# Split-weight products of a block issued by kind, the low weights waited for at the last third

**Profiler page.** How to read it: one execution, slowest core, us unless ns; L and a number is a source line. 1 busy time by engine, 2 the same in 40 slices (tenths; PEclk the granted TensorE clock), 3 DMA queues, 4 the chain that set the end, 5 groups by cost and what they waited for, 6 DMA issues and landing times.

```text
span 2151.0 us, 31960 instructions
## 1 busy us (share of the span) xinstructions
PE 2087.0 (97%) x12604; PEld 1784.4 (83%) x12605; DVE 1734.9 (81%) x1995; ACT 1260.7 (59%) x1272; POOL 47.9 (2%) x83
## 2 busy tenths in 40 slices
PE   8999999998999999999999999999999999999996
PEld 7889996877789979799988878888888888888885
DVE  7758887796688878778788778988888888888886
ACT  5654444632354455753345777777677777777774
POOL 0000001000000000000000000000000000000000
PEclk9999999998799999999999999999999999999998
DMA  7358861201377644387864349898989898989894
GB/s 258 128 189 281 298 232 63 105 21 41 130 262 262 251 158 160 115 301 296 298 251 143 126 184 361 332 363 326 357 329 365 325 368 321 366 327 355 346 360 178
DMA packets 79070, 534.09 MB, mean 248 GB/s; under 512 B 11648, under 2 KB 13056, under 8 KB 15216
## 3 DMA queue, kind: packets, MB, share of 16 engines
q1 hardware_dynamic: 71440, 481.04, 60.0%
q0 software_dynamic: 7376, 51.25, 6.5%
q10 hardware_dynamic: 144, 0.26, 0.0%
HBM read 531.47 MB, written 1.05 MB: 248 GB/s over the span
## 4 chain that ended last, share of the span: by engine, by line
PE 86%; DVE 7%; ACT 3%; DMA 2%; issue 1%; SPq 0%; DVEq 0%; ACTq 0%
PE bank L735 25%; PE bank L2771 23%; PE bank L766 12%; PE bank L2814 11%; PE bank L746 3%; DMA ring<-in_experts 1%; PE bank L2742 1%; PE bank L409 1%; DVE weights_lo L2267 1%; PE bank L2789 1%; DVE weights_lo L373 1%; ACT weights_hi L365 1%; ACT weights_hi L2261 1%; DVE AT L2096 1%; DVE S L2095 1%
## 5 line engine op out<-in xcount | busy, mean ns | idle before, releaser
L2267 DVE TENSOR_TENSOR weights_lo<-ring,weights_hi 128x2048 fp32r<-128x2048 f32 x289 | 657.8, 2283 | 100.2 <-ACT weights_hi L2261 97.2
L2261 ACT CAST weights_hi<-ring 128x2048 fp32r<-128x2048 f32 x288 | 550.6, 1915 | 160.3 <-PE bank L2771 60.7
L735 PE MATMUL bank<-acts_hi,weights_hi 128*128 128x256 f32 x1600 | 458.1, 286 | 8.2 <-DVE acts_lo L395 4.3
L373 DVE TENSOR_TENSOR weights_lo<-ring,weights_hi 128x2048 fp32r<-128x2048 f32 x162 | 370.3, 2290 | 111.6 <-ACT weights_hi L365 110.1
L365 ACT CAST weights_hi<-ring 128x2048 fp32r<-128x2048 f32 x162 | 308.9, 1909 | 251.0 <-PE bank L735 224.2
L735 PE MATMUL bank<-acts_hi,weights_lo 128*128 128x256 f32 x1600 | 452.1, 283 | 0.0
L735 PE MATMUL bank<-acts_lo,weights_hi 128*128 128x256 f32 x1600 | 450.7, 282 | 0.0
L735 PEld LDWEIGHTS bank<-acts_hi,weights_hi 128*128 128x128 f32 x1600 | 302.0, 189 | 17.5 <-issue 12.9
L2771 PE MATMUL bank<-weights_hi,xg_hi 128*128 128x512 f32 x768 | 308.4, 402 | 1.0 <-DVE xg_lo L2890 0.4
L735 PEld LDWEIGHTS bank<-acts_lo,weights_hi 128*128 128x128 f32 x1600 | 302.2, 189 | 2.7 <-issue 1.4
L2771 PE MATMUL bank<-weights_hi,xg_lo 128*128 128x512 f32 x768 | 303.7, 395 | 0.0
(11 more groups left out here) (467 smaller groups left out, 2743.7 us busy)
## 6 DMA issues: line engine op xcount, KB each, us to landing
ring<-in_experts SPq DMA_DIRECT2D x288, 1024.0 KB, 5.4
ring<-in_dense SPq DMA_DIRECT2D x162, 1024.0 KB, 4.9
ada<-in_ada POOLq DMA_DIRECT2D x48, 1024.0 KB, 5.1
silu_c<-in_c SPq DMA_DIRECT2D x3, 512.0 KB, 6.2
resid<-in_x SPq DMA_DIRECT2D x1, 1024.0 KB, 6.7
out<-resid SPq DMA_DIRECT2D x2, 512.0 KB, 2.6
cst<-in_consts SPq DMA_DIRECT2D x1, 649.5 KB, 9.9
kh<-in_rwkv_g SPq DMA_DIRECT2D x1, 512.0 KB, 7.1
```

Of the source, the lines that this page charges most:

```text
L373: nc.vector.tensor_tensor(split[1][:, n % SPLITS, :], ring[:, n % RING, :], split[0][:, n % SPLITS, :].bitcast(F32), ALU.subtract).then_in ...
L735: ins = nc.tensor.matmul(bank[:, f * T:(f + 1) * T], split[w][:, m % SPLITS, k * 256 + f * P:k * 256 + (f + 1) * P], acts[x][:, k, :], sta ...
L2261: nc.scalar.copy(split[0][:, (moe_first + j) % SPLITS, :], ring[:, slot, :]).then_inc(hi_ready, 1)
L2267: ins = nc.vector.tensor_tensor(split[1][:, at, lo:hi], ring[:, (moe_first + j) % RING, lo:hi], split[0][:, at, lo:hi].bitcast(F32), ALU.s ...
```

**Timings so far.**

- median of 3 runs: 2150.48 us (2148.81 to 2155.33)
- profiled execution: 2152.8 us
- its span on the core: 2151.0 us, mean granted TensorE clock 0.981
- PE busy / PEld busy: 2087.0 us (97%) / 1784.4 us (83%)
- DVE busy / ACT busy: 1734.9 us (81%) / 1260.7 us (59%)
- moved from HBM: 531.47 MB, 248 GB/s over the span

**Reference program.**

```python
# first block, two layers
h = h + moba_attention(rms_norm(h, norm_mix[0]), attn_w_qkv, attn_w_o, cos, sin)
h = h + conv_ffn(rms_norm(h, norm_ffn[0]), ffn_w_gate[0], ffn_w_up[0], ...)
h = h + rwkv7_time_mix(rms_norm(h, norm_mix[1]), ...)
h = h + conv_ffn(rms_norm(h, norm_ffn[1]), ffn_w_gate[1], ffn_w_up[1], ...)
x = rms_norm(h, norm_final)
# second block, two layers: lru beside differential attention, then a feed-forward part
x = x + g1 * (concat([lru, att]) @ w_out[l])
f = swiglu(h, wg, wu, wd)                       # l = 0
f = sum over 8 experts of gate[e] * swiglu(h, wg[e], wu[e], wd[e])   # l = 1
x = x + g2 * f
return rmsnorm(x, final_g)
```

**Modification.** The kinds of products become the outer choice, and k the inner one, in all five places. Where weights are moving, a second list puts both kinds with high weights first. Ahead of a block PE waits for `hi_ready` alone; ahead of the kind with low weights, which now comes last, it waits for `taken`, once in a block (in `to_features` in the first half alone, in the last block of a projection in the first quarter). The wait for at_lo in `to_features` stands in the first kind (w + x == 0) of the first half. Numbers of matmuls, weight loads, transfers and copies stay.

```diff
-        def landed(pe, m):
+        def high_landed(pe, m):
+            pe.wait_ge(hi_ready, m + 1)
+
+        def low_landed(pe, m):
             pe.wait_ge(taken, m + 1)
...
         PARTS = ((0, 0), (0, 1), (1, 0))
+        LOW_WEIGHTS_LAST = ((0, 0), (1, 0), (0, 1))
...
         def to_features(pe, m, bank, no=None):
-            landed(pe, m)
+            high_landed(pe, m)
             for f in range(2):
-                for k in range(KT):
-                    if no is not None and f == 0 and k % 2 == 0:
-                        pe.wait_ge(at_lo, 4 * no + k // 2 + 1)
-                    for w, x in PARTS:
+                for w, x in PARTS:
+                    if f == 0 and w == 1:
+                        low_landed(pe, m)
+                    for k in range(KT):
+                        if no is not None and f == 0 and w + x == 0 and k % 2 == 0:
+                            pe.wait_ge(at_lo, 4 * no + k // 2 + 1)
                         ins = nc.tensor.matmul(bank[:, f * T:(f + 1) * T],
...
         def to_tokens(pe, m, bank):
-            landed(pe, m)
+            high_landed(pe, m)
             for t in range(TT):
-                for k in range(KT):
-                    for x, w in PARTS:
+                for x, w in LOW_WEIGHTS_LAST:
+                    if t == 0 and w == 1:
+                        low_landed(pe, m)
+                    for k in range(KT):
...
         def project(pe, m, c, count, src, tile=None):
-            landed(pe, m)
+            high_landed(pe, m)
...
             if last:
-                steps = [(f, t, x, w, h) for t in range(TT) for h in range(2) for f in range(2) for x, w in PARTS]
+                steps = [(f, t, x, w, h) for t in range(TT) for h in range(2) for x, w in LOW_WEIGHTS_LAST for f in range(2)]
             else:
-                steps = [(f, t, x, w, h) for f in range(2) for t in range(TT) for x, w in PARTS for h in range(2)]
+                steps = [(f, t, x, w, h) for x, w in LOW_WEIGHTS_LAST for f in range(2) for t in range(TT) for h in range(2)]
             for n, (f, t, x, w, h) in enumerate(steps):
+                if n == (4 if last else 16):
+                    low_landed(pe, m)
...
-            def arrival(eng, n, key):
+            def high_arrival(eng, n, key):
+                eng.wait_ge(hi_ready, n * EXPERT_BLOCKS + (moe_first + first_use[key] + 1))
+
+            def low_arrival(eng, n, key):
                 eng.wait_ge(taken, n * EXPERT_BLOCKS + (moe_first + first_use[key] + 1))
...
-                        arrival(pe, n, (name, c, half))
+                        high_arrival(pe, n, (name, c, half))
                         slot = slot_of[name, c, half]
-                        for k in range(4):
-                            for x, w in PARTS:
+                        for x, w in LOW_WEIGHTS_LAST:
+                            if w:
+                                low_arrival(pe, n, (name, c, half))
+                            for k in range(4):
...
-                            arrival(pe, n, ("down", c, half))
+                            high_arrival(pe, n, ("down", c, half))
                             slot = slot_of["down", c, half]
-                            for f in range(2):
-                                q = 2 * half + f
-                                for x, w in PARTS:
+                            for x, w in LOW_WEIGHTS_LAST:
+                                if w:
+                                    low_arrival(pe, n, ("down", c, half))
+                                for f in range(2):
+                                    q = 2 * half + f
                                     for b in range(2):
```

More of the change, by code:

```diff
@@ L740, in to_tokens @@
         def to_tokens(pe, m, bank):
-            landed(pe, m)
+            high_landed(pe, m)
             for t in range(TT):
-                for k in range(KT):
-                    for x, w in PARTS:
+                for x, w in LOW_WEIGHTS_LAST:
+                    if t == 0 and w == 1:
+                        low_landed(pe, m)
+                    for k in range(KT):
                         ins = nc.tensor.matmul(bank[:, t * 256:(t + 1) * 256], acts[x][:, k, t * P:(t + 1) * P],
                                                split[w][:, m % SPLITS, k * 256:(k + 1) * 256],
-                                               start=(k == 0 and w + x == 0), stop=(k == KT - 1 and x == 1))
+                                               start=(k == 0 and w + x == 0), stop=(k == KT - 1 and w == 1))
             ins.then_inc(used, 1)
@@ L768, in project @@
                                        start=(c == 0 and f == 0 and w + x == 0),
-                                       stop=(last and f == 1 and x == 1))
+                                       stop=(last and f == 1 and w == 1))
                 if last and n in (5, 11, 17):
@@ L2766, in up @@
                             pe.wait_ge(m_xlo, n * 2 + (half + 1))
[L2767 removed]
+                        high_arrival(pe, n, (name, c, half))
                         slot = slot_of[name, c, half]
[L2769 to L2770 removed]
+                        for x, w in LOW_WEIGHTS_LAST:
+                            if w:
+                                low_arrival(pe, n, (name, c, half))
+                            for k in range(4):
                                 ins = nc.tensor.matmul(bank[:], xp[x][:, 4 * half + k, :], split[w][:, slot, k * 512:(k + 1) * 512],
                                                        start=(half == 0 and k == 0 and w + x == 0),
[L2773 removed]
+                                                       stop=(half == 1 and k == 3 and w == 1))
                         ins.then_inc(used, 1)
@@ L2816, in pe_pass @@
                                                                start=(c == 0 and q == 0 and w + x == 0),
-                                                               stop=(c == CH - 1 and q == 3 and x == 1))
+                                                               stop=(c == CH - 1 and q == 3 and w == 1))
                             ins.then_inc(used, 1)
```

**Predicted.** TensorE, busy 2087.0 of 2151.0 us and 86% of the chain, was taken as the bound. Terms -2.1 + 0 + 0 + 10.1 + 1.6 = +9.6 us on the median 2150.5 gave 2160.1 us, range 2152 to 2168.

**Outcome.** Change in run time: +0.59%.

The change takes 2162.80 us (median of 6 runs, 2159.59 to 2166.16). The kernel before, run beside it on the same chip, takes 2149.97 us (6 runs, 2148.81 to 2155.33). The ratio is 1.0059, with a 95% interval from 1.0049 to 1.0069: slower by 0.59%, some 12.7 us. The forecast was 2160.1 us in a range of 2152 to 2168, slower with a chance of 0.74. The profiled execution took 2164.4 us, so 1.6 above the median.

What follows compares the result with a forecast made beforehand.

Steps and rivals of the forecast that it cites:

- High weights first: Blocks, clearest in the expert stage, stop standing still for their low weights: -2.1 us, bounds 0 and -3.1.
- one of the signs named for being wrong: Expert line L2771 now waiting for weights_lo inside a block would show the prediction wrong; no size given.
- 450 added waits and the order: One more wait in each of 162 dense and 288 expert blocks, and products ordered by kind: 0 us each.
- The pieces of 96: Runs of 96 products at dense line L735; leaving 11.39 to 11.53 us would show the prediction wrong.
- The at_lo waits: In eight `to_features` blocks all four chunk waits move into the first pass, ending each 12 products later: +10.1 us.
- the 15 to 20 that were named: Sign of being right: waits of dense line L735 for acts_lo grow from 8.7 to some 15 to 20 us.
- The clock: Stops in the eight blocks bring TensorE's granted clock down; one fall counted, +1.6 us, bounds 0 and 12.8.
- hidden downstream: Delay at six of eight blocks is absorbed by ACT and DVE work: 2151.1, up to 2156 us; chance 0.22.
- Clock at most of the eight: The granted clock falls at four to eight of the eight blocks: 2165 to 2171 us; chance 0.17.
- Closer products: The 4800 products of dense line L735 run closer together, 18.8 us saved, giving 2141 us; chance 0.04.
- does not do what it says: Waits stay where they were because the low half must be waited for anyway; no change, no chance of its own.

Runs made afterwards that it cites:

- the second experiment: The kernel before, with only the first half of the eight first blocks in the changed order and with its waits; 2168.79 us, ratio 1.0082.
- the first experiment: The changed kernel, with the first half of the eight first blocks run as in the kernel before; 2151.16 us, ratio 0.9992.
- the fourth: The changed kernel, but the eight blocks' first pass waits for at_hi from the second chunk on, the low-activation pass for at_lo; 2153.11 us, ratio 1.0006.
- the repeated run: The changed kernel unaltered, measured again on another experiment's chip against the kernel before; 2165.99 us, ratio 1.0058.
- the full filling: The changed kernel plus four unused 128-column matmuls in the program behind each of the first three chunks' pairs in the eight blocks; 2167.44 us, ratio 1.0070.

**Why the prediction was right.**

The sign, the place and the mechanism of the delay were right. That the time came within 2.7 us is in good part luck: the clock cost 5 to 7 us more than the sum held, and of what it did not hold at all 7.9 us came back (5.8 and 2.1 in the table) and 3.7 were added. The forecast itself had up to three falls; four or five is the rival's case, to which it gave 0.17.

- **High weights first, -2.1 us.** In the trace it happened: no stop for weights_lo is left, and the expert stage is 2.1 us shorter. In time it was not resolved (0.9992 against 0.9998), and the kernel with the old waits had only 0.8 us of such stops in the run of the second experiment, so 3.1 us in the earlier trace rows was one run's number. A stop inside a block, one of the signs named for being wrong, did come in the first experiment and in the fourth, 0.8 us on each list. So the term is open.
- **450 added waits and the order, 0.** Right: 0.9992 with all of them but the eight blocks. The pieces of 96 stayed at 11.39 to 11.53 us. How many stand near 11.39 differs (9 of the 28 near either value in the profile before, 20 of 26 in that of the change, 23 of 26 in the second experiment, which has the old order outside the eight blocks), so it is not the order that sets it.
- **The at_lo waits, +10.1 us.** Right, block by block. Where the clock stayed at 1.00: 1.38 us at 143 (7.22-5.84 in the repeated run) where 1.44 was predicted, 1.10 at 366 for 1.06, 1.14 and 1.21 at 919 and 1135 for 1.22. Taken for all eight by kind that is 3 x 1.38 + 2 x 1.10 + 3 x 1.175 = 9.9 us. The waits of L741 for acts_lo grew to 21.5 us on the list, a little above the 15 to 20 that were named, but 8.7 and 21.5 both count some stops twice.
- **The clock, +1.6 us: the step that failed.** "I count one fall" stood in the prediction, between a pause that brought a fall and one that did not the earlier trace rows. The profile has five in the eight blocks, its repetition four: 18.2-9.9=8.3 us and 62.86-46.47-9.9=6.5 us. A fall by itself was well priced (8.16-5.61-1.10=1.45 us at 390). What misled is that only pauses ahead of a dense block were looked at. The prediction said itself that TensorE would now work some 1 us in the 2.4 us from first to last chunk, after a pause; it gave that no weight in the count. As measured, TensorE was busy for 1.58 of the 3.60 us up to 151.60 in the changed kernel, and for 2.52 of the 3.80 us up to 145.80 before; at 151.65 its clock was 0.50, at 145.84 it was 1.00. These shares alone do not tell the two apart: up to 615.90, where the clock fell too, TensorE was busy for 2.31 of 3.40 us. By the rule on long waits cited from the Trainium skill (TensorE: Matmul & The Clock Gate, "Loop structure matters more than you think"), as the prediction applied it, all eight would fall. The traces agree at four or five of eight, though at the seven behind the kernel's first block no stop of the loads is over 1.70 us; and none of the eight fell where the waits were filled by four matmuls.
- **What came back.** The fall at 899 us and another at 1228 were absent in both profiles of the change, the one at 1245 in one of the two, and the dense stages' products stood closer by 2.1 us. The prediction had none of this. The fall at 899 was absent as well in six of the eight profiles of other edits, that of the order alone among them, and present in those with all chunks first and with the low chunk behind, so it is not shown to be the change that took it away. The one at 1228 was absent in all three profiles with the thin pass and in that of the full filling, and present in the rest; what took it away there stays open.

The rivals: *hidden downstream* falls, as in the account the shift of every first block is still there at the next one, less what the table's own rows take off. *Clock at most of the eight* was what the trace shows; its time, 2165 to 2171, is missed from below by what came back, and met by the repetition (2165.99). *Closer products* and *does not do what it says* are out.

The remark that the first pass "reads no low activations" and so waits oddly holds for chunks two to four. For the first chunk of the feed-forward norms, where DVE writes acts_lo from the bank (`acts_lo<-bank` in the earlier trace rows), the wait also tells that DVE has read the bank into which the block writes.

**What to carry to other kernels.**

When a loop's order is turned round, a wait that stood inside it keeps its text but not its meaning: count how many products are left behind the last release, before and after, and put the wait ahead of the products that read the data. A block fed in chunks can lose twice: once by the work pushed behind the last chunk, and, here at four or five blocks of eight, once more by the clock behind a thin stretch, so price both. Where a new order paid here, it took with each chunk all products that it allowed, and left those of the late half one chunk behind.

**What the hardware showed beyond that.**

- The falls of the clock come at the same places: in three profiles with the thin pass, the blocks of 16.9, 390, 600 and 807 us had one each time, the one of 143 in two of three, and those of 366, 919 and 1135 never. So neither "each" nor "by chance" is the right count; what sets the places apart was not found.
- Work without use held the clock at 1.00: four matmuls (as the profile counts them) behind each of three pairs did so at seven of the eight blocks, eight at all of them.
- A matmul of float32 operands of 128 columns stands in the profile as two matmuls with two weight loads (eight for four, in 1.06 us), so a filling must be counted by the profile and not by the program.
